# Absorbed queries in two row halves one page later, and the first mixed rows turned beside the last page group

**Profile.** One profiled execution on the slowest core, in us unless ns is written; L12 is line 12 of the kernel. 1 busy time (PEld: TensorE's weight loads), 2 busy tenths in 40 slices (PEclk: granted clock), 3 DMA queues, 4 the chain that ended last, 5 costly groups with the idle time before them and its releaser, 6 DMA issues.

```text
span 2979.2 us, 55907 instructions
## 1 busy us (share of the span) xinstructions
PE 2917.3 (98%) x20229; PEld 1778.0 (60%) x20229; DVE 1584.9 (53%) x3545; ACT 1038.0 (35%) x2161; POOL 331.3 (11%) x467
## 2 busy tenths in 40 slices
PE   7999999999999999999999999999999999999999
PEld 4666667755555555555466667666555555555554
DVE  3566656555655555554146566565556555555531
ACT  1333333333444444442023333343243444444410
POOL 1110000001111111110010000000211111111100
PEclk9999999999999999999999999999999999999999
DMA  7000000014122222223520000000422222122322
GB/s 274 30 17 17 17 17 17 14 50 114 50 58 58 57 57 53 63 77 114 196 95 17 17 17 20 15 17 14 131 51 54 57 56 60 51 61 55 104 87 81
DMA packets 192165, 179.56 MB, mean 60 GB/s; under 512 B 93769, under 2 KB 171666, under 8 KB 189842
## 3 DMA queue, kind: packets, MB, share of 16 engines
q1 hardware_dynamic: 190144, 175.18, 19.2%
q10 hardware_dynamic: 1746, 0.81, 0.1%
HBM read 153.41 MB, written 22.50 MB: 59 GB/s over the span
## 4 chain that ended last, share of the span: by engine, by line
PE 90%; DVE 6%; ACT 3%; issue 1%; DMA 0%; POOL 0%; SPq 0%; DVEq 0%; ACTq 0%
PE ps L1842 30%; PE ps L1431 12%; PE ps L1935 7%; PE ps L1858 4%; PE ps L1829 4%; PE ps L1871 4%; PE ps L1664 4%; PE ps L1425 3%; PE ps L1686 2%; PE ps L1629 2%; PE ps L1442 2%; PE ps L1860 2%; PE ps L1437 2%; PE ps L1608 1%; PE ps L1636 1%
## 5 line engine op out<-in xcount | busy, mean ns | idle before, releaser
L1316 DVE TENSOR_REDUCE w_in<-w_in 128x8 f32<-128x512 f32 x512 | 351.3, 686 | 545.4 <-ACT w_in L817 542.1
L1842 PE MATMUL ps<-w_uk,region 128*128 128x512 f32 x1248 | 585.9, 597 | 0.8
L1431 PE MATMUL ps<-w_in,xT 128*128 128x256 f32 (+6 forms) x1360 | 380.2, 433 | 0.5 <-DVE xT L936 0.2
L817 ACT ACTIVATE w_in<-ps 128x512 f32<-128x512 f32 x512 | 305.7, 597 | 210.2 <-PE ps L1842 193.6
L1842 PE MATMUL ps<-w_uk,xT 128*128 128x512 f32 x800 | 376.5, 598 | 0.5
L1842 PEld LDWEIGHTS ps<-w_uk,region 128*128 128x128 f32 x1248 | 216.0, 191 | 190.4 <-issue 189.6
L1431 PEld LDWEIGHTS ps<-w_in,xT 128*128 128x128 f32 (+1 forms) x1360 | 247.6, 186 | 112.1 <-issue 69.3
L538 POOL TENSOR_TENSOR rs<-us,mhalf 128x1 f32<-128x1 f32 (+4 forms) x132 | 130.9, 991 | 1379.5 <-DVE us L974 740.2
L1842 PEld LDWEIGHTS ps<-w_uk,xT 128*128 128x128 f32 x800 | 138.8, 191 | 123.5 <-issue 123.5
L1829 PEld LDWEIGHTS ps<-ident,region 128*128 128x128 f32 x960 | 115.8, 141 | 110.5 <-issue 106.3
L796 ACT COPY region<-ps 128x512 f32<-128x512 f32 x156 | 91.3, 585 | 250.6 <-PE ps L1829 249.4
(11 more groups left out here) (401 smaller groups left out, 4072.0 us busy)
## 6 DMA issues: line engine op xcount, KB each, us to landing
region<-in_cache_ckv SPq DMA_DIRECT2D x480, 128.0 KB, 2.0
w_in<-in_w_in SPq DMA_DIRECT2D x16, 1240.0 KB, 11.1
mix_rows<-xn SPq DMA_DIRECT2D x16, 512.0 KB, 2.9
region<-in_cache_kpe SPq DMA_DIRECT2D x512, 16.0 KB, 1.8
region<-in_w_out SPq DMA_DIRECT2D x8, 1024.0 KB
xt<-in_x_prompt SPq DMA_DIRECT2D x11, 512.0 KB, 4.2
xt<-x_mid SPq DMA_DIRECT2D x11, 512.0 KB, 4.6
region<-in_w_mem_kv SPq DMA_DIRECT2D x2, 2048.0 KB, 24.3
```

The costliest lines, as they stand in the source:

```text
L817: tell(act.activation(sqb[:, j % 2, :], ps[:, 2 + j % 2, :], ACT.Square), s.pkn_sq, np_)
L1316: tell(dve.tensor_reduce(pst[:, 0, j * H:j * H + H], heads(sqb[:, j % 2, :], H), X, ALU.add), s.pkn_red, np_)
L1431: ins = mm(out, xT[:, k, 0:T], w_in[:, k, c0:c0 + w], start=k == 0, stop=k == KD - 1)
L1842: ins = mm(ps[:, 2 + j % 2, :], page[:, o_:o_ + P], w_uk[:, c, :], start=c == 0, stop=c == 1)
```

**Timings so far.**

| | before |
|---|---|
| median of 3 runs | 2985.49 us (2984.62 to 2989.36) |
| profiled execution | 2980.95 us, span 2979.2 us |
| TensorE busy | 2917.3 us (98%) |
| TensorE's weight loads | 1778.0 us (60%) |
| VectorE busy | 1584.9 us (53%) |
| ScalarE busy | 1038.0 us (35%) |
| GpSimd busy | 331.3 us (11%) |
| TensorE on the chain of waits | 90% |

**Computes.**

```python
def _mla_keys(c, kpe, pos, w_uk, g_k):
    k_nope = jnp.einsum('bpr,rhd->bphd', c, w_uk)
    kpe_h = jnp.broadcast_to(kpe[:, :, None, :], k_nope.shape[:3] + (ROPE_DIM,)).astype(k_nope.dtype)
    k = _rmsnorm(jnp.concatenate([k_nope, kpe_h], axis=-1), g_k)
    return _rope_tail(k, pos)

def _mla_sample(q, c_new, kpe_new, pos_new, cache_ckv, cache_kpe, page_table, layer, w_uk, g_k):
    ...
    def page_step(carry, inp):
        phys, j = inp
        c_blk = cache_ckv[layer, phys]
        kpe_blk = cache_kpe[layer, phys]
        pos = j * page + jnp.arange(page, dtype=jnp.int32)
        k = _mla_keys(c_blk, kpe_blk, pos, w_uk, g_k)
        sc = jnp.einsum('bthd,bphd->bhtp', q, k).astype(jnp.float32) * MLA_SCALE
        return _online_update(carry, sc, c_blk), None
    ...

def _merge(x, mla_lat, w_uv, gate_mla, gla_o, g_gla_o, gate_gla, mem_o, gate_mem, w_out):
    ...
    mix = jnp.concatenate([jax.nn.silu(gate_mla) * mla_o,
                           jax.nn.silu(gate_gla) * gla_o,
                           jax.nn.silu(gate_mem) * mem_o], axis=-1)
    return x + mix @ w_out
```

**Modification.** The absorbed queries move from page 5 of group 0 to page 6, and their loop is turned so that consecutive products take partitions 0 to 63 and 64 to 127 in turn. `turn_rows(0)` and the two copies `turned(0)` move from behind the last group to its last page: on TensorE ahead of that page's keys, on ScalarE ahead of its square, on VectorE ahead of its sum.

```diff
@@ -810,6 +810,8 @@
                             tell(act.copy(rotT, ps[:, 7, 0:2 * P].rearrange("p (c n) -> p c n", c=2)), s.rotT_evac, n0)
                         if j == G - 1 and k + 1 < DB * NG:
                             copy_pair(k + 1, 0)
+                        elif j == G - 1:
+                            turned(0)
                         act.wait_ge(s.pkn_ps, np_ + 1)
                         if np_ >= 2:
 
@@ -828,14 +830,13 @@
                         own(act.activation(sm[:, 3:4], sm[:, 2:3], ACT.Exp))
                         tell(act.activation(psb[:, k % 2, :], psb[:, k % 2, :], ACT.Exp), s.pp_ready, n0)
 
-                for k in range(DB * NG):
-                    act_group(k)
                 def turned(t):
                     n, T, p = NT * L + t, tok(t), t % 2
                     act.wait_ge(s.mT_ps, n + 1)
                     tell(act.copy(m_T[p][:, 4:8, 0:T], ps[:, 1, :].rearrange("p (k n) -> p k n", k=4)[:, :, 0:T]), s.mT_evac_a, n)
 
-                turned(0)
+                for k in range(DB * NG):
+                    act_group(k)
                 softmax(DB * NG - 1, 5)
                 turned(1)
                 act.wait_ge(s.fold_ready, 4 * L + 2)
@@ -1303,6 +1304,11 @@
                         own(tt(fold[:, 0:64], ident[:, 0:64], ident[:, 64:128], ALU.add))
                         own(cp(fold[:, 64:128], fold[:, 0:64]))
 
+                def turned(t):
+                    n, T, p = NT * L + t, tok(t), t % 2
+                    dve.wait_ge(s.mT_ps, n + 1)
+                    tell(cp(m_T[p][:, 0:4, 0:T], ps[:, 0, :].rearrange("p (k n) -> p k n", k=4)[:, :, 0:T]), s.mT_evac, n)
+
                 def dve_group(k):
 
                     n0 = L * DB * NG + k
@@ -1312,6 +1318,8 @@
                         if j == (0 if k else 3):
                             dve.wait_ge(s.kpe_rot, n0 + 1)
                             tell(dve.tensor_reduce(kk[:, k % 2, :], rtmp[:, 1, :].rearrange("p (j n) -> p j n", j=G), X, ALU.add), s.kk_ready, n0)
+                        if j == G - 1 and k + 1 == DB * NG:
+                            turned(0)
                         dve.wait_ge(s.pkn_sq, np_ + 1)
                         tell(dve.tensor_reduce(pst[:, 0, j * H:j * H + H], heads(sqb[:, j % 2, :], H), X, ALU.add), s.pkn_red, np_)
                         if k:
@@ -1362,11 +1370,6 @@
                     dve_group(k)
                     if k:
                         gather(k - 1)
-                def turned(t):
-                    n, T, p = NT * L + t, tok(t), t % 2
-                    dve.wait_ge(s.mT_ps, n + 1)
-                    tell(cp(m_T[p][:, 0:4, 0:T], ps[:, 0, :].rearrange("p (k n) -> p k n", k=4)[:, :, 0:T]), s.mT_evac, n)
-
                 def added(t, c):
                     n, T, p, w = NT * L + t, tok(t), t % 2, slice(512 * c, 512 * c + 512)
                     dve.wait_ge(s.y_ps, n_y(L, t) + c + 1)
@@ -1732,13 +1734,14 @@
                         for h in range(H):
                             ins = tp(ps[:, 5, h * TS:h * TS + TS], qrep[:, h * P:h * P + P], ident[0:TS, 0:TS])
                         ins.then_inc(s.qnT_ps, 1)
-                    if k == 0 and j == 5:
+                    if k == 0 and j == 6:
                         pe.wait_ge(s.qnT_evac, L + 1)
-                        for h in range(H):
-                            w = slice(NOPE * (h % 2), NOPE * (h % 2) + NOPE)
+                        for hp in range(4):
                             for c in range(2):
-                                o_ = c * 256 + (h // 2) * TS
-                                ins = mm(ps[:, 4 + 2 * (h % 2), o_:o_ + TS], ukT[w, h // 2, c * P:c * P + P], qnT[w, (h // 2) * TS:(h // 2) * TS + TS], start=True, stop=True)
+                                o_ = c * 256 + hp * TS
+                                for e in range(2):
+                                    w = slice(NOPE * e, NOPE * e + NOPE)
+                                    ins = mm(ps[:, 4 + 2 * e, o_:o_ + TS], ukT[w, hp, c * P:c * P + P], qnT[w, hp * TS:hp * TS + TS], start=True, stop=True)
                         ins.then_inc(s.qt_ps, 1)
 
                     if k == 1 and j == 0:
@@ -1879,6 +1882,14 @@
                     pe.wait_ge(s.pd_ready, L * DB * NG + k + 1)
                     mm(ps[:, 7, 384:512], ones[:], dg, start=True, stop=True).then_inc(s.pmb_ps, 1)
 
+                def turn_rows(t):
+                    n = NT * L + t
+                    pe.wait_ge(m_in[t % 2], 16 * (L * (NT - NT // 2 if t % 2 == 0 else NT // 2) + t // 2 + 1))
+                    if t:
+                        pe.wait_ge(s.mT_evac, n)
+                        pe.wait_ge(s.mT_evac_a, n)
+                    rows_T(m_rows[t % 2], tok(t), s.mT_ps)
+
                 def pe_group(k):
 
                     n0 = L * DB * NG + k
@@ -1897,6 +1908,8 @@
                             continue
                         if j == G - 1 and k + 1 < DB * NG:
                             turn_pair(k + 1, 0)
+                        elif j == G - 1:
+                            turn_rows(0)
                         keys(k, j)
                         if j == (1 if k else 5):
 
@@ -1915,14 +1928,6 @@
 
                 for k in range(DB * NG):
                     pe_group(k)
-                def turn_rows(t):
-                    n = NT * L + t
-                    pe.wait_ge(m_in[t % 2], 16 * (L * (NT - NT // 2 if t % 2 == 0 else NT // 2) + t // 2 + 1))
-                    if t:
-                        pe.wait_ge(s.mT_evac, n)
-                        pe.wait_ge(s.mT_evac_a, n)
-                    rows_T(m_rows[t % 2], tok(t), s.mT_ps)
-
                 def project_out(t, c, k0, k1):
 
                     n, p = NT * L + t, t % 2
@@ -1936,7 +1941,6 @@
                     if k1 == KD:
                         ins.then_inc(s.y_ps, 1)
 
-                turn_rows(0)
                 maxima_T(DB * NG - 1)
                 pe.wait_ge(s.w_more_in, 16 * (5 + NG) * (L + 1))
                 project_out(0, 0, 0, 4)
```

**Predicted.** TensorE was taken to bound the kernel, with 90% of the chain of waits. Terms of 3.2, 1.0, 0.8 and 0.9 us sum to 5.9 us, taken as 5.4 us: 2980.1 us, range 2977.0 to 2983.5.

**Effect.** Run time stayed within half a per cent, down by 0.22%.

| | before | after |
|---|---|---|
| median | 2984.34 us (19 runs, 2980.58 to 2989.36) | 2978.32 us (19 runs, 2972.73 to 2982.43) |
| ratio, 95% interval | | 0.9978 (0.9971 to 0.9984) |
| span of the profiled execution | 2979.2 us | 2971.8 us |
| TensorE busy in it | 2917.3 us | 2913.3 us |

The change saves 6.0 us by the medians, 4.8 to 8.7 us by the interval. In the listings the lines of the kernel after are 2 to 13 higher: the absorbed queries are L1744 (L1741 before), the key products L1845 (L1842), the project-out L1940 (L1935), the maxima's reduce L1343 (L1335), VectorE's copy of the first turned rows L1310 (L1368).

The account below looks back on a forecast made before the run.

Parts of the forecast that it names:

- The stop of 1.62 us in each layer goes: Start of the sample phase: one page later, key products of 1.72 us cover TensorE's stop ahead of the absorbed queries; 3.2 us.
- Alternating row halves overlap as those of the memory scores do: Absorbed queries, 32 instructions in 2.05 us: alternating row halves overlap, saving 0.5 us per layer, 1.0 us in all.
- the half clock behind the stop in the second layer: Second layer's key products behind the stop, 3.59 us where 1.9 is usual: 1.6 us if the fall goes; 0.8 counted.
- At the end of the pages the maxima come one copy (0.70 us) later: End of the pages: maxima 0.70 us later, yet project-out starts near 1379.85, not 1380.32; 0.45 us per layer, 0.9 in all.
- 5.4 us in all, 2980.1 us: Whole kernel: the sum of 5.9 us taken as 5.4 us, for 2980.1 us, range 2977.0 to 2983.5.
- The 0.5 us taken off for a new order of ScalarE and VectorE: Whole sum: some may be lost in new order of ScalarE and VectorE, so 5.9 us becomes 5.4 us.
- the smaller chance: Whole kernel: faster by over 0.2% was given 0.44, within 0.2% 0.52, slower 0.04.

**Why the prediction was right, and where it was not.**

The main cause of the gain is that TensorE no longer stops ahead of the absorbed queries, 1.62 us in each layer. With the move to the later page alone the kernel took 2976.59 us (6 runs) against 2984.84 us, ratio 0.9972 (0.9960 to 0.9984); the whole change took 2978.32 us against 2984.34 us, 0.9978 (0.9971 to 0.9984). That the part alone looks better than the whole fits the clock of its few runs: three of the six had the highest mean granted clock seen, 0.998, against five of 19 with the whole change. The two other parts alone changed the time by nothing that the medians can show: 0.9995 (0.9986 to 1.0004) for the turned rows, 1.0003 (0.9994 to 1.0013) for the row halves.

- *The stop of 1.62 us in each layer goes, since one page's key products (1.72 us) stand in front: 3.2 us.* Right; two transposes of 0.22 us stand there as well. The wait of 3.2 us in two times is gone from TensorE's list with the move alone and with the whole change, and stays with either of the other parts alone. The first layer's stretch from the key products of pages 3 and 4 to the first scores fell from 13.64 to 11.96 us with the move alone, and to 11.90 us with the whole change. The first 0.07 us beyond the stop come from starting behind a busy engine: the absorbed products take 1.98 us there in the old order, 2.05 us behind the stop.
- *Alternating row halves overlap as those of the memory scores do, and save 0.5 us per layer, 1.0 us in all.* This step failed. With the new loop alone the 32 instructions took 2.00 us in place of 2.05 us, 0.10 us over both layers. The memory scores, with 256 moving columns per product, come faster than their columns alone would take (134 ns against 215 ns), but that gain was carried over to products of 64 columns, whose pace the columns don't set: with 32, 64 and 128 of them the 32 instructions took 1.91, 1.93 and 1.98 us. Some 60 ns per instruction is a floor for these products; 64 columns alone would take 54 ns, so there was no column time left to overlap. Besides, the old order already changed the half behind every second product. What sets the floor is open. The weights' width alone doesn't: products with 64 weight columns and 8 moving columns also come every 56 ns (23 in 1.29 us in the kernel before). Nor does the instruction alone: the scores against the pages, with 64 weight columns and results in the two halves of PSUM's partitions by turns, with 64 moving columns too, come every 29 ns (8 in 0.23 us). The Trainium skill, "TensorE: Matmul & The Clock Gate", section "LDWEIGHTS (loading the stationary operand)", says that a load's time goes by its columns and not by its rows; the trace agrees as to the rows (188 ns for 64 rows by 128 columns, 190 ns for 128 by 128), so halving the rows shortens no load. That section's formula gives 107 ns for 128 columns, while these products with their loads come every 60 ns and the loads' records are 188 ns long; the measurement decides.
- *If the half clock behind the stop in the second layer goes with it, 1.6 us more; half of it, 0.8 us, was counted.* Where the fall goes, the saving has the size that was priced, 1.70 us, and so twice what was counted: the second layer's stretch went from 15.34 to 11.90 us, the first layer's from 13.64 to 11.90. Right behind the absorbed queries of the second layer the granted clock was at the lower level, 1.2 GHz, in two of the three profiled kernels that keep the stop (before: 0.51 for 3.4 us; and the row halves alone, where four key products took 3.58 us) and in none of the three that lose it (the later page alone, the whole change, and the whole change with 32 and 128 moving columns). With the turned rows alone the stop was there and the clock stayed at 1.00. So the stop goes with the fall often, not each time; with one profile of each kernel that it is the cause is not shown. Some 10 us later, behind the small products of the new tokens, the clock fell before and after the change alike (0.54 and 0.55), which the prediction didn't see as it looked only behind the stop. That fall is no fixed thing either: of the six profiled kernels the one with 32 and 128 moving columns lacks it, and the one with the turned rows alone has it in the first layer too.
- *At the end of the pages the maxima come one copy (0.70 us) later, yet the project-out starts 0.45 us earlier, 0.9 us in all.* Right in the sum, by luck in its parts. The maxima came 0.70 us later against the last group's page-5 square, as forecast, and the first half of the project-out ended 13.74 us behind it in place of 14.23: 0.49 us per layer, also with this part alone (13.73 us). But the project-out started only 0.26 us earlier (10.30 against 10.56 us behind the square), as the transpose between took 0.37 us where the forecast left about 0.15 us for it. The other 0.23 us was not forecast: its first half took 3.44 us right behind the transpose, against 3.67 us behind a wait. TensorE now waits 0.8 us per layer for the maxima, where it used to wait 1.0 us for VectorE's copy of the turned rows.
- *5.4 us in all, 2980.1 us.* The time lies in the range of 2977.0 to 2983.5 us, and the sum came near since sizes were off in opposite ways: 0.9 us too much for the row halves, 0.9 us too little for the clock as the profiles show it. The 0.5 us taken off for a new order of ScalarE and VectorE had no row behind it, and no loss of that kind shows. The forecast also started from 2985.49 us, a median of three runs; over 19 runs before takes 2984.34 us. The gain of 0.22% (0.16 to 0.29%) lies just past the line of 0.2%, above which the prediction saw the smaller chance (0.44, against 0.52 for within 0.2%).

How much of the median is clock can be read from the runs themselves, since each lists its mean granted clock:

| mean granted clock | before: runs, median us | after: runs, median us | difference us |
|---|---|---|---|
| 0.995 | 12, 2985.06 | 3, 2980.27 | 4.8 |
| 0.996 | 5, 2983.31 | 5, 2979.17 | 4.1 |
| 0.997 | 3, 2981.55 | 6, 2977.45 | 4.1 |
| 0.998 | none of 22 | 5, 2974.16 | none |

The runs of before are 22, taken beside those of the single parts; the two that the table leaves out had 0.994. At the same mean clock the change is worth 4.1 to 4.8 us, which is what the rows give without the clock: 2 x 1.74 + 2 x 0.49 = 4.46 us. In the same way the later page alone is worth 3.3 to 5.7 us (one run at each clock; the rows give 2 x 1.68 = 3.36 us) and the turned rows alone 0.3 to 1.7 us (the rows give 1.0 us). The rest of the gain, 1 to 2 us, is a higher mean clock, and over the runs this goes with the missing stop: 0.9967 and 0.9970 for the whole change and the later page alone (19 and 6 runs), 0.9952 to 0.9954 for the three kernels that keep it (22, 11 and 10 runs). The size fits one fall of some 1.7 us less per execution, but the clocks differ by more than one fall: 0.0013 of 2980 us is 3.9 us at full speed. A mean doesn't show where in the execution falls went, and the profiles have others, such as the one at 106 to 120 us (0.63 before, 0.88 after), in code that did not change. So that the missing stop raises the clock is likely, and how is not shown.

**What to carry to other kernels.**

On an engine that is busy 98% of the time, look for the few places where it stops, find what it waits for, and put the next independent piece of work in front; a stop of 1.6 us was fully hidden by 1.9 us of products and transposes that were due anyway. Before counting on overlap between parts of the array, see what sets the pace of those very products: if their columns alone would take less than the pace that is measured, there is nothing to share. When single runs differ by more than the change, compare runs of equal mean clock, and weigh the clock's own share apart. When a step moves ahead on a chain of another engine, count both the delay that it adds there (0.70 us) and what it takes from behind that chain's end.

**What the runs showed of the hardware.**

Instructions of float32 products of 64 rows by 128 weight columns came every 60 to 62 ns whether 32, 64 or 128 columns moved (1.91, 1.93 and 1.98 us for 32), and changing the row half behind every product instead of every second one took 0.05 us off 2.05 us. With 64 weight columns and 8 moving columns they came every 56 ns (23 in 1.29 us), and with 64 and 64, the results in the two halves of PSUM's partitions by turns, every 29 ns (8 in 0.23 us). The fall of the granted clock to 1.2 GHz right behind the absorbed queries lasted about 3.4 us and cost about 1.7 us of full-speed products. Another stood at the same later place of the second layer before and after the change (0.54 and 0.55), behind the small products of the new tokens, though TensorE was busy throughout; in one of the six profiled kernels it was missing there.
